# Retention's values by Strassen's seven block products, with the head's small products and token sums moved

## The edit

The values' weights are laid out in quarters, and a head's values become seven block products (value_product), each of two token tiles and four k steps, three matmuls of 256 columns each. Sums of the weight blocks are made on VectorE (value_first, value_sums), the middle forms are split again (value_mid_hi, value_mid_lo), and the blocks of the result are combined in rt by ScalarE copies and VectorE additions. In the first head the token sums (turned) are issued ahead of the first rotary. The gate factor is multiplied in before the root instead of after it. The small products of the root stand between other block products of the gates.

```diff
+            def load_after_values(src, pair, s, h):
+                sp.wait_ge(vml_ok, 3 * h + 2 + s)
...
+            def value_mid_hi(h, i):
+                s, cols = value_forms(i)
+                act.wait_ge(vp_done, 5 * h + i + 1)
+                act.wait_ge(vs_ok, 4 * h + i + 2)
+                nc.scalar.activation(w_hi[:, s, cols], raw[:, s, cols], ACT.Copy).then_inc(vmh_ok, 1)
...
-                split(p0 + 1, 0, UW)
-                rotated(h, 0)
-                split(p0 + 1, 1, UW)
-                rotated(h, 1)
                 if first:
                     for f in range(4):
                         turned_hi(f, t_f32(f))
+                split(p0 + 1, 0, UW)
+                rotated(h, 0)
+                if first:
+                    act.wait_ge(vs_ok, 1)
+                    split(pv, 1, UW)
+                    rotated(h, 1)
                 else:
-                    for s in range(2):
-                        split(p0 + 2, s, UW)
+                    split(p0 + 1, 1, UW)
+                    rotated(h, 1)
+                    split(pv, 0, UW)
+                    act.wait_ge(vs_ok, 4 * h + 1)
+                    split(pv, 1, UW)
                 n0, n1 = gate_unit(h, 0), gate_unit(h, 1)
                 c0, c1 = sg[:, 0:2, :], sg[:, 2:4, :]
+                value_mid_hi(h, 0)
+                act.wait_ge(vp_done, 5 * h + 2)
+                act.wait_ge(qlo_ok, 4 * h + 4)
+                nc.scalar.activation(rt[:, 0:2, 0:HALF], ps[:, 4:6, HALF:S], ACT.Copy).then_inc(va_ok, 1)
+                value_mid_hi(h, 1)
+                value_mid_hi(h, 2)
+                act.wait_ge(vp_done, 5 * h + 4)
+                for a in range(2):
+                    done = nc.scalar.activation(rt[:, 2 * a:2 * a + 2, HALF:S],
+                                                ps[:, 6:8, a * HALF:(a + 1) * HALF], ACT.Copy)
+                done.then_inc(va_ok, 1)
+                act.wait_ge(vp_done, 5 * h + 5)
+                nc.scalar.activation(rt[:, 2:4, 0:HALF], ps[:, 4:6, 0:HALF], ACT.Copy).then_inc(va_ok, 1)
                 split_summed(n0, pv + 1, 0)
-                act.wait_ge(w_used, 2 * pv + 2)
+                act.wait_ge(vd_ok, 3 * h + 3)
                 for t in range(PT):
-                    nc.scalar.activation(v_hi[:, t, :], ps[:, 4 + t, :], ACT.Copy,
+                    nc.scalar.activation(v_hi[:, t, :], rt[:, t, :], ACT.Copy,
                                          scale=rcol[:, 0, t:t + 1]).then_inc(vhi_ok, 1)
                 split_summed(n1, pv + 1, 1)
...
+            def value_first(h, pair):
+                dve.wait_ge(w_loaded[1], 16 * (pair + 1))
+                nc.vector.tensor_tensor(raw[:, 1, wide(0)], raw[:, 1, wide(0)], raw[:, 1, wide(1)],
+                                        ALU.add).then_inc(vs_ok, 1)
+            def value_sums(h, pair):
+                dve.wait_ge(w_lo_ok, 2 * pair + 2)
+                nc.vector.tensor_tensor(raw[:, 0, wide(0)], raw[:, 0, wide(0)], raw[:, 1, wide(0)],
+                                        ALU.add).then_inc(vs_ok, 1)
+                dve.wait_ge(vs_ok, 4 * h + 2)
+                nc.vector.tensor_tensor(raw[:, 0, wide(1)], raw[:, 0, wide(1)], raw[:, 0, wide(0)],
+                                        ALU.add).then_inc(vs_ok, 1)
+                nc.vector.tensor_tensor(raw[:, 1, wide(0)], raw[:, 0, wide(0)], raw[:, 1, wide(1)],
+                                        ALU.subtract).then_inc(vs_ok, 1)
+            def value_mid_lo(h, i):
+                s, cols = value_forms(i)
+                dve.wait_ge(vmh_ok, 3 * h + i + 1)
+                nc.vector.tensor_tensor(w_lo[:, s, cols], raw[:, s, cols], w_hi[:, s, cols].bitcast(F32),
+                                        ALU.subtract).then_inc(vml_ok, 1)
...
-                rotary(p0, 0, h, first)
-                split(p0 + 1, 0, UW)
-                rotated_lo(h, 0)
-                rotary(p0, 1, h)
-                split(p0 + 1, 1, UW)
-                rotated_lo(h, 1)
-                if first:
                     turned(0)
                     turned(1)
                     turned_lo(0)
@@ -1212,17 +1268,48 @@
                     turned(3)
                     turned_lo(2)
                     turned_lo(3)
+                rotary(p0, 0, h, first)
+                split(p0 + 1, 0, UW)
+                rotated_lo(h, 0)
+                if first:
+                    value_first(h, pv)
+                    rotary(p0, 1, h)
+                    split(pv, 1, UW)
+                    rotated_lo(h, 1)
                 else:
-                    for s in range(2):
-                        for e in range(4):
-                            add_head(h - 1, s, e, p0 + 1)
-                        split(p0 + 2, s, UW)
+                    rotary(p0, 1, h)
+                    split(p0 + 1, 1, UW)
+                    rotated_lo(h, 1)
+                    for e in range(4):
+                        add_head(h - 1, 0, e, p0 + 1)
+                    split(pv, 0, UW)
+                    value_first(h, pv)
+                    for e in range(4):
+                        add_head(h - 1, 1, e, p0 + 1)
+                    split(pv, 1, UW)
+                value_sums(h, pv)
+                value_mid_lo(h, 0)
+                dve.wait_ge(va_ok, 3 * h + 1)
+                nc.vector.tensor_tensor(rt[:, 0:2, 0:HALF], ps[:, 4:6, 0:HALF], rt[:, 0:2, 0:HALF],
+                                        ALU.add).then_inc(vd_ok, 1)
+                value_mid_lo(h, 1)
+                value_mid_lo(h, 2)
                 sum_first(n0, pv + 1, 0)
-                split_summed(n0, pv + 1, 0)
+                dve.wait_ge(va_ok, 3 * h + 3)
+                dve.wait_ge(w_used, 2 * pv + 1)
+                nc.vector.tensor_tensor(rt[:, 2:4, 0:HALF], ps[:, 6:8, HALF:S], rt[:, 2:4, 0:HALF],
+                                        ALU.add).then_inc(vd_ok, 1)
+                split(pv + 1, 0, UW)
+                dve.wait_ge(w_used, 2 * pv + 2)
+                for a in range(2):
+                    low = rt[:, 2 * a:2 * a + 2, HALF:S]
+                    done = nc.vector.scalar_tensor_tensor(low, ps[:, 4:6, 0:HALF], -1.0, low, ALU.mult, ALU.subtract)
+                done.then_inc(vd_ok, 1)
+                other_sums(n0, pv + 1, 0)
                 sum_first(n1, pv + 1, 1)
                 for t in range(PT):
                     dve.wait_ge(vhi_ok, 4 * h + t + 1)
-                    nc.vector.scalar_tensor_tensor(v_lo[:, t, :], ps[:, 4 + t, :], rcol[:, 0, t:t + 1],
+                    nc.vector.scalar_tensor_tensor(v_lo[:, t, :], rt[:, t, :], rcol[:, 0, t:t + 1],
                                                    v_hi[:, t, :].bitcast(F32), ALU.mult,
                                                    ALU.subtract).then_inc(vlo_ok, 1)
...
+                def gated(m):
+                    dve.wait_ge(sq_ok, SQ_HEAD + 4 * h + m + 1)
+                    dve.wait_ge(sg_ok, 4 * h + m + 1)
+                    nc.vector.tensor_tensor(rt[:, m, :], ps[:, m, :], sg[:, m, :], ALU.mult).then_inc(on_ok, 1)
                 def normalised(m):
-                    dve.wait_ge(sq_ok, SQ_HEAD + 4 * h + m + 1)
-                    nc.vector.tensor_tensor(rt[:, m, :], ps[:, m, :], rbc[:, 1, :], ALU.mult).then_inc(on_ok, 1)
-
-                def gated(m):
-                    dve.wait_ge(sg_ok, 4 * h + m + 1)
                     dve.wait_ge(on_ok, 4 * h + m + 1)
-                    nc.vector.tensor_tensor(sg[:, m, :], rt[:, m, :], sg[:, m, :], ALU.mult).then_inc(ot_ok, 1)
+                    nc.vector.tensor_tensor(sg[:, m, :], rt[:, m, :], rbc[:, 1, :], ALU.mult).then_inc(ot_ok, 1)
...
                 mid_lo(n1, 1, 1)
-                if not final:
-                    cross_sums(CROSS_HEAD + h, SQ_HEAD + 4 * h + 4)
-                mid_lo(n1, 1, 2)
                 if final:
                     variance(ST_HEAD + h, 1, R_V, bank=4)
+                    mid_lo(n1, 1, 2)
+                    gated(0)
+                    gated(1)
+                    dve.wait_ge(bc_ok, 1)
+                    normalised(0)
+                    normalised(1)
+                    o_lo_part(0)
+                    o_lo_part(1)
                     add_c12(n1, c1, 6)
                     gate_in(2)
-                    dve.wait_ge(bc_ok, 1)
-                    for m in range(2):
-                        normalised(m)
-                        gated(m)
-                    o_lo_part(0)
-                    o_lo_part(1)
                     sub_lower(n1, pv + 1, 1, c1, 6)
                     gate_in(3)
-                    for m in range(2, RV_T):
-                        normalised(m)
-                        gated(m)
+                    gated(2)
+                    gated(3)
+                    normalised(2)
+                    normalised(3)
                     o_lo_part(2)
                     o_lo_part(3)
                     split(pv + 2, 1, UW)
                 else:
```

(150 more changed lines are left out.)

## What the kernel has to compute

```python
def retention(h, w_in, w_o):
    q, k, v, g = jnp.split(h @ w_in, [...], axis=-1)     # h 512x1024; 4 heads; q, k 256 and v, g 512 columns a head
    q, k = rotary(q), rotary(k) * R_QK_DIM ** -0.5
    def step(state, inp):                                # chunks of 64 tokens
        s = einsum(qi, ki) * intra
        o = einsum(s, vi) + einsum(qi, state) * q_dec
        state = state * chunk_dec + einsum(ki * k_dec, vi)
        return state, o
    o = o * rsqrt(mean(o * o, axis=-1) + EPS)
    return (silu(g) * o) @ w_o
```

## The kernel as it stood

| what | value |
|---|---|
| time, median of 3 runs | 1274.8 us (1274.11 to 1275.11) |
| the profiled execution's own time / its span | 1274.89 us / 1272.8 us |
| PE, share of the span / of the chain that ended last | 99% / 94% |
| DVE, ACT, POOL, share of the span | 62%, 39%, 12% |
| DVE in the first head | done with ngain at 506.9 us, its first rotary at 516.63 us |
| last token part (tT_lo) of the first head | starts at 542.46 us |
| first head, q and k end, values start on PE | 522.02 us |
| PE's wait for part_r, heads 0 to 2 | 4.9 us in 3 times, longest 1.6 us |
| PE's wait for p_lo before the last head's projection | 2.9 us, once |
| gates of head 1, first product | 655.1 us |
| granted clock on PE, 553 to 566 us (after the 5.0 us wait) | 0.78 |
| POOL's root step in head 0 (L1407) | 581.25 us, 2.90 us long |

### Its profile

One profiled execution on the slowest core, in us unless ns is written; L12 is line 12 of the kernel. 1 busy time (PEld: TensorE's weight loads), 2 busy tenths in 40 slices (PEclk: granted clock), 3 DMA queues, 4 the chain that ended last, 5 costly groups with the idle time before them and its releaser, 6 DMA issues.

```text
span 1272.8 us, 16384 instructions
## 1 busy us (share of the span) xinstructions
PE 1255.4 (99%) x6119; PEld 1050.6 (83%) x6119; DVE 788.3 (62%) x1034; ACT 494.4 (39%) x707; POOL 155.2 (12%) x138
## 2 busy tenths in 40 slices
PE   9999999999999999989999999999999999999999
PEld 8777888888888888888898888888888888888887
DVE  6786686666663333776756756847877776764221
ACT  6663454444433222253233333334544444442120
POOL 3751300000000001302202202202000000000000
PEclk9999999999999999989999999999999999999999
DMA  7112222222222225202312212312223222222322
GB/s 243 67 34 100 78 97 99 99 99 99 99 68 91 91 101 187 83 33 108 104 62 108 99 46 94 127 39 100 100 88 118 88 89 91 95 78 94 111 91 89
DMA packets 22031, 120.46 MB, mean 95 GB/s; under 512 B 2692, under 2 KB 3976, under 8 KB 11240
## 3 DMA queue, kind: packets, MB, share of 16 engines
q1 hardware_dynamic: 21048, 117.61, 26.4%
q10 hardware_dynamic: 720, 1.97, 0.4%
q0 software_dynamic: 224, 0.35, 0.1%
HBM read 117.81 MB, written 2.11 MB: 94 GB/s over the span
## 4 chain that ended last, share of the span: by engine, by line
PE 94%; DVE 3%; POOL 1%; issue 1%; ACT 0%; DMA 0%; DVEq 0%; POOLq 0%; ACTq 0%
PE ps L1549 28%; PE ps L1551 28%; PE ps L1550 28%; PE ps L1910 2%; PE ps L1911 2%; PE ps L1912 2%; PE ps L1602 1%; POOL rt L1529 1%; PE ps L1699 1%; PE ps L1686 1%; PE ps L1677 1%; DVE w_lo L757 1%; DVE tT_lo L1188 0%; PE ps L1596 0%; DMA rbc<-root_mem 0%
## 5 line engine op out<-in xcount | busy, mean ns | idle before, releaser
L757 DVE TENSOR_TENSOR w_lo<-raw,w_hi 128x2048 fp32r<-128x2048 f32 (+1 forms) x115 | 248.6, 2162 | 126.0 <-ACT w_hi L389 126.0
L1549 PE MATMUL ps<-h_hi,w_hi 128*128 128x512 f32 x832 | 324.3, 390 | 0.0
L1550 PE MATMUL ps<-h_lo,w_hi 128*128 128x512 f32 x832 | 323.7, 389 | 0.0
L1551 PE MATMUL ps<-h_hi,w_lo 128*128 128x512 f32 x832 | 323.7, 389 | 0.0
L389 ACT ACTIVATE w_hi<-raw 128x2048 fp32r<-128x2048 f32 (+1 forms) x115 | 202.7, 1763 | 182.3 <-PE ps L1551 176.9
L1549 PEld LDWEIGHTS ps<-h_hi,w_hi 128*128 128x128 f32 x832 | 156.2, 188 | 32.5
L1551 PEld LDWEIGHTS ps<-h_hi,w_lo 128*128 128x128 f32 x832 | 156.2, 188 | 32.4
L1550 PEld LDWEIGHTS ps<-h_lo,w_hi 128*128 128x128 f32 x832 | 156.2, 188 | 32.3
L1549 PE MATMUL ps<-g_hi,w_hi 128*128 128x512 f32 x352 | 136.9, 389 | 0.0
L1550 PE MATMUL ps<-g_lo,w_hi 128*128 128x512 f32 x352 | 136.9, 389 | 0.0
L1551 PE MATMUL ps<-g_hi,w_lo 128*128 128x512 f32 x352 | 136.9, 389 | 0.0
(11 more groups left out here) (219 smaller groups left out, 1887.6 us busy)
## 6 DMA issues: line engine op xcount, KB each, us to landing
raw<-in_w_up SPq DMA_DIRECT2D x44, 1024.0 KB, 4.8
raw<-in_w_ret SPq DMA_DIRECT2D x32, 1024.0 KB, 4.8
raw<-in_w_dn SPq DMA_DIRECT2D x32, 704.0 KB, 4.0
raw<-in_w_ao SPq DMA_DIRECT2D x4, 1024.0 KB, 4.8
raw<-in_w_q SPq DMA_DIRECT2D x3, 1024.0 KB, 5.1
gain_x<-in_xT SPq DMA_DIRECT2D x7, 256.0 KB, 4.6
out<-gain_x SPq DMA_DIRECT2D x7, 256.0 KB, 5.1
rbc<-root_mem SPq DMA_DIRECT2D x6, 256.0 KB, 3.1
```

Source lines behind the costliest of these rows:

```text
L757: nc.vector.tensor_tensor(w_lo[:, s, 0:cols], raw[:, s, 0:cols], w_hi[:, s, 0:cols].bitcast(F32), ALU.subtract).then_inc(w_lo_ok, 1)
L1549: nc.tensor.matmul(dst, st[0], mv[0], start=start, stop=False)
L1550: nc.tensor.matmul(dst, st[0], mv[1], start=False, stop=False)
L1551: return nc.tensor.matmul(dst, st[1], mv[0], start=False, stop=stop)
```

## On the chip

Change in run time: +0.37%.

The changed kernel took 1280.65 us (median of 13 runs), the kernel before 1275.11 us on the same chips: a ratio of 1.0037 with a 95% interval of 1.0029 to 1.0046, so about 4.7 us slower (the two medians lie 5.5 us apart). One of the 13 runs took 2083.8 us at a mean granted clock of 0.556; the ratio is of the other twelve. The profiled execution took 1279.98 us, with a span of 1277.8 us against 1272.8 before.

What follows compares the result with a forecast made beforehand. TensorE, busy for 99% of the span, was taken to set the time by its instructions plus few idle stretches. Sum: 1274.8 - 6.4 + 10 + 3 - 1.5 - 2 = 1277.9 us; predicted 1278, range 1271 to 1284.

Steps and rivals of the forecast that it cites:

- The products, 1.6 us less a head: Values on TensorE: 96 matmuls of 512 columns become 168 of 256, 21.8 to 20.2 us; 6.4 us less in all.
- The gates' fifth product, 2.5 us of standing a head: Gates' first half: added VectorE work starts v_lo 4.2 us later, TensorE stands about 2.5 us a head, +10 us.
- The first head, net 3 us: Head 0: values wait for both rotaries behind token sums, 8 us idle; 5.0 us v_lo wait goes; net +3 us.
- The root and the last head, 3.5 us less: Gates' second half: part_r waits go, root wait remains, -1.5 us; last head's wait before projection shrinks, -2 in the sum.

## Looking back

### Why the prediction was right, point by point

The kernel became slower because the seven block products put VectorE work in front of TensorE that cost it more waiting than the shorter products saved: in each of heads 1 and 2 the values took 1.6 us less and the gates' first half 2.6 us more, and in head 0 the values started 9.8 us later behind the root columns, of which the old wait of 5.0 us ahead of the gates was won back (that head grew by 5.4 us in all). Three kernels separate the cost: with only the small products moved and the plain values kept, the kernel took 0.9945 of the time before; with the seven products in heads 1 to 3 as well, 0.9978; with them in all four heads and the token sums moved forward, 1.0037. So they cost about 4 us in heads 1 to 3 and 7.5 us in head 0, 11.7 us in all, and the rest of the change gave back 7.0 us.

- **Direction and total.** 1278 us was forecast from 1274.8 before; 1275.1 before and 1280.65 after were measured, within the range of 1271 to 1284. The growth was 3.2 us by the forecast and 4.7 us by the ratio, and "slower by over 0.2%", which had been given the largest chance (0.57), is what came.
- **The products, 1.6 us less a head.** Right: 21.76 us became 20.16 in heads 1 to 3. In head 0 the gain was eaten by the lower clock after its long wait: 21.86 us, with a granted clock of 0.75 in its first 7.5 us.
- **The gates' fifth product, 2.5 us of standing a head.** The forecast was that v_lo, the low part of the values, would come later in VectorE's queue and push back the c11 sum, which has to take the first product out of its bank before the fifth is added there. Right in its mechanism: v_lo began 1.4 us behind the gates' first product (1.5 had been added up), and the gates' first half grew by 2.6 us in heads 1 and 2. With the c11 sum and the low part of the first middle form (the block sum of the weights that the fifth product reads) put ahead of v_lo's last tile on VectorE, and their inputs made earlier on ScalarE, the kernel took 0.9997 of the time before instead of 1.0037. Head 3 grew by 3.5 us, 0.9 of it at the lower clock. Head 0 took 3.7 us more than the 10.1 of an undisturbed stage, but had taken 2.7 us more before as well, so only 1.1 us shows as growth. The four heads add up to 9.9 us of growth, where 10 had been put down; that they meet so closely is partly the clock's doing.
- **The first head, net 3 us.** The token sums were to go ahead of both rotaries, the values to wait for both, and the old wait for v_lo to go. Right in its mechanism, short in one size. The values were to start near 530 us, after 8 us of waiting. They started at 532.47 after 9.6 us. The token sums took 14.3 us (507.2 to 521.5) and not the 12.2 they took before, as a group of four operations took 3.74 us instead of 1.66 beside a GpSimd product. Against that, the old 5.0 us wait went, as forecast. With the values' first two products waiting for the first rotary only and the third for the second, the kernel took 1.0007 of the time before, so the wait for both rotaries is 2 to 4 us of the loss. With head 0's values and token order as before the loss turned into a gain (0.9978). Seven products in head 0 with the rotaries left ahead of the token sums were not run, so the share of the token order alone is not shown.
- **The root and the last head, 3.5 us less.** Near by the stages, undersized by the runs. The second half of the gates shrank by 0.4 us in heads 0 and 1 (0.5 had been forecast), since the wait for part_r (1.6 us) gave way to one for GpSimd's root step (up to 1.4 us). In head 2 it shrank by 1.75 us, but about 1.3 us of that is a stretch at the lower clock in the trace before. The last head shrank by 2.75 us, where 2 had been put down. Without the clock's share the four make 4.0 us. The small products alone made the kernel 7.0 us faster (0.9945, interval 0.9926 to 0.9963), twice the term. In its trace 2.4 us of that are less time at the lower clock in the gates of heads 0 and 2, which the sum did not have, and 0.4 us a shorter q and k stage and projection ahead of head 1's values.
- **The terms against the total.** The block products and the token sums were put at 6.6 us of loss (10 and 3 less 6.4) and cost 11.7 by the ratios; the small products were put at 3.5 us of gain and gave 7.0. The two errors, 5.1 and 3.5 us, pull against each other, so it is partly luck that the forecast missed the growth by only 1.5 us. Of the spans' 5.1 us, 0.9 lie before the first head's root columns and behind the start of the last projection, in unchanged code, and their cause stays open: the four other kernels, with the same code ahead of these columns, started them at 504.52 us once and at 505.27 to 505.40 three times.

### What to carry to other kernels

Fewer columns on TensorE paid here only as far as the additions that replace them ended on VectorE before TensorE asked for them: list, for each block product, what must have ended by its start, and add up the queue in front of it. Where a queue is late, try its order first: two small operations moved ahead of v_lo's last tile and the p parts, and their inputs moved forward on ScalarE, gave 5 us here, with no work removed. Then ask whether the change pays at all: with that order heads 2 and 3 took 99.06 us each, and with plain values 99.01 and 98.95, so the 1.6 us saved on the products bought nothing. A change that has two parts should be timed by part: one part here gained 7 us and the other lost 12, and the total of 5 us says neither. The fastest of the kernels measured is the one that moves the small products and leaves the values alone, at 1268.88 us.

### What the runs showed of the hardware that had not been expected

**VectorE and GpSimd lengthened each other.** GpSimd's timeline in the changed kernel and in the kernel before, csr in head 0:

```profile
514.30 3.87 POOL L1609 TENSOR_TENSOR csr<-rt,rbc 128x512 f32<-128x512 f32 x2 [5.95 <-DMA rbc<-root_mem]
```

```profile
513.99 2.53 POOL L1523 TENSOR_TENSOR csr<-rt,rbc 128x512 f32<-128x512 f32 x2 [6.08 <-DMA rbc<-root_mem]
```

Before, VectorE idled in that time; now the four operations of L1239 run beside it and take 3.74 us together, where the same four took 1.66 us, alone, before. The two GpSimd products took 1.3 us longer and VectorE's group 2.1 us. The single instructions of the changed kernel show it more closely, GpSimd's first product and then VectorE's first two of L1239:

```profile
514.30 2.44 POOL L1609 TENSOR_TENSOR csr<-rt,rbc 128x512 f32<-128x512 f32 x1 [5.95 <-DMA rbc<-root_mem]
```

```profile
515.50 1.52 DVE L1239 SCALAR_TENSOR_TENSOR pf<-gain_x,ngain,sg 128x256 f32<-128x256 f32 x1
```

```profile
516.94 1.51 DVE L1239 SCALAR_TENSOR_TENSOR pf<-gain_x,ngain,sg 128x256 f32<-128x256 f32 x1
```

GpSimd's first product took 2.44 us, where it took 1.28 before, and beside it a VectorE subtraction that started at 514.36 kept its 1.22 us: about what GpSimd lost. Then VectorE's first two operations took 1.52 and 1.51 us, where each took 0.48 before, and the last two, with GpSimd nearly done, 0.47 us each. So each engine seems to have stood while the other ran, one instruction at a time. The Trainium skill's page "SBUF — State Buffer", section "Who interferes with whom", says that a VectorE instruction with two SBUF inputs contends with a GpSimd instruction that reads SBUF, and that it is the order of issue that decides which of two contending instructions blocks the other. The trace agrees: both of the large inputs of L1239 lie in SBUF, as do those of csr, and both engines' instructions grew, 1.28 to 2.44 us and 0.48 to 1.52. That the port is the cause was not tried by itself.

**Short waits were followed by the lower clock in some places and not in others.** After the 1.8 us wait in head 3 of the changed kernel, matmuls of 256 columns start 0.21 us apart instead of 0.12 for some 3.5 us:

```profile
867.17 0.45 PE L1996 MATMUL ps<-tT_hi,w_hi 128*128 128x256 f32 x1 [1.81 <-DVE sg L1195]
867.42 0.42 PE L1997 MATMUL ps<-tT_lo,w_hi 128*128 128x256 f32 x1
867.64 0.42 PE L1998 MATMUL ps<-tT_hi,w_lo 128*128 128x256 f32 x1
```

The windows view of the same kernel has a granted clock of 0.57 from 867 to 871 us, most of it at the lower of the two levels, 1.2 GHz, and 1.00 in the same stage of head 1, which had a wait of 1.7 us:

```profile
867.00:871.00 4.00, 3.83 (x19) 3.86 (x20) 2.57 (x7) 1.76 (x5) 0.00 (x0) 0.57 0.15 23
```

```profile
659.30:672.00 12.70, 10.51 (x86) 10.16 (x85) 10.90 (x21) 7.81 (x15) 0.00 (x0) 1.00 0.14 39
```

This head's stage took 13.65 us and those of heads 1 and 2 took 12.77: the stretch shows as 0.9 us. The kernel before has a like stretch in head 2 (0.73 from 780.0 to 786.3 us, behind a wait of up to 1.6 us for part_r); with the small products alone, where that wait is gone and one of up to 1.4 us for GpSimd's root step has come, that stage ran at 1.00. A difference of a microsecond between two single traces can be this and no effect of a change.
